# Where the last conv taps, a normalisation's Ln and the next x stand in their queues

## What was changed

Four edits. From lag 16 on the taps' sums stand in F16 (chunks 5 and 6 of it) and no longer in csb and tmp; lag 16 waits for the last reading of F16 by the mixer's normalisation, and the norm's Ln and the first two silus wait only for lag 16. On ScalarE the norm's Ln and Exp come behind the conv deviations. On VectorE 4 taps instead of 10 stand ahead of `norm_lo`, and the last 6 taps come behind `conv_half(p, 0)`. The load of x for pass 1 is issued behind block u0's successor in the ring, two blocks earlier.

```diff
--- before.py
+++ after.py
@@ -726,7 +726,7 @@
                 q.wait_ge(S['nh'], 8 * i + 8)
             if kind == 'a' and p > 1:
 
-                q.wait_ge(*conv_ready(p - 1, 7))
+                q.wait_ge(S['tap'], 60 * (p - 2) + 34)
             q.wait_ge(ps_full, full('nq', p, kind))
             h.activation(out=s[:, :n], in_=ps('nq', p, kind)[:, :n], func=AF.Ln, bias=eps[:, 0:1],
                          scale=1.0 / D).then_inc(S['nln'], 1)
@@ -833,12 +833,6 @@
             conv_z(p, c0 + 3)
             conv_sq(p, c0 + 3)
             gates('ga', p, [c0 + 1, c0 + 2])
-            if nxt is not None:
-                norm_ln('a', nxt, tmp[:, 2, :], T)
-                norm_exp('a', nxt, tmp[:, 2, :], T)
-                if nxt == NTILE:
-                    norm_ln('ah', nxt, tmph[:, 2, :], 32)
-                    norm_exp('ah', nxt, tmph[:, 2, :], 32)
             for j in range(parts('cl', p)):
                 n = 32 if j else T
                 s = tmph[:, 1, :] if j else dev[:, :]
@@ -855,6 +849,12 @@
 
                     q.wait_ge(S['nln'], at_n('ah', 0))
                 h.activation(out=dst[:, :n], in_=s[:, :n], func=AF.Copy).then_inc(S['cA'], 1)
+            if nxt is not None:
+                norm_ln('a', nxt, tmp[:, 2, :], T)
+                norm_exp('a', nxt, tmp[:, 2, :], T)
+                if nxt == NTILE:
+                    norm_ln('ah', nxt, tmph[:, 2, :], 32)
+                    norm_exp('ah', nxt, tmph[:, 2, :], 32)
             gates('ga', p, [c0 + 3])
             for c in range(c0, c0 + 4):
                 for j in range(parts('cs', p)):
@@ -864,7 +864,8 @@
                         q.wait_ge(S['cy'], at('cy', wp, wc, j if wp == p else parts('cy', wp) - 1))
                     q.wait_ge(S['ct'], at('ct', p, c, j))
                     if p > 0 and c < 2:
-                        q.wait_ge(*conv_ready(p, 6))
+
+                        q.wait_ge(S['tap'], 60 * (p - 1) + 33)
                     src = zh[:, c % 4, :] if j else zr[:, c % 4, :]
                     dst = smallh[:, c % 2, :] if j else csb[:, c % 2, :]
                     h.activation(out=dst[:, :n], in_=src[:, :n], func=AF.Silu, bias=ccol(C_GNB, l, c),
@@ -1063,7 +1064,7 @@
                 src = hglu[:, c, HG0 - lag:HG0 - lag + T]
                 col = C_TAP + (layer(p) * 2 + c - 6) * 32 + lag
                 w = consts[:, col:col + 1]
-                s = acc[c - 6]
+                old, s = acc[c - 6], acc[c - 6] if lag < 16 else F16[:, c - 1, :]
                 if lag == 0:
                     q.wait_ge(S['ab'], at('ab', p, 7, parts('ab', p) - 1))
                     if p == NTILE:
@@ -1073,16 +1074,18 @@
 
                     q.wait_ge(S['cy'], at('cy', p - 1, 7, parts('cy', p - 1) - 1))
                     q.wait_ge(S['nh'], at_n8('f' if p > NTILE else 'b', p - 1, 7))
-                    if p > 1:
-                        q.wait_ge(S['yt'], 2 * (p - 1))
                     h.tensor_scalar(out=s, in0=src, scalar1=w, scalar2=None, op0=ALU.mult).then_inc(S['tap'], 1)
                     continue
+                if lag == 16:
+
+                    q.wait_ge(S['vh'], at_b(p, 3))
                 q.wait_ge(S['tap'], 60 * (p - 1) + i - 1)
+                prev = old if lag == 16 else s
                 if lag < CW - 1:
-                    h.scalar_tensor_tensor(out=s, in0=src, scalar=w, in1=s, op0=ALU.mult,
+                    h.scalar_tensor_tensor(out=s, in0=src, scalar=w, in1=prev, op0=ALU.mult,
                                            op1=ALU.add).then_inc(S['tap'], 1)
                 else:
-                    h.scalar_tensor_tensor(out=By[:, c, :], in0=src, scalar=w, in1=s, op0=ALU.mult,
+                    h.scalar_tensor_tensor(out=By[:, c, :], in0=src, scalar=w, in1=prev, op0=ALU.mult,
                                            op1=ALU.add).then_inc(S['yt'], 1)
 
         def gated(p, stage, c, j, dst):
@@ -1234,15 +1237,16 @@
                                     op=ALU.mult).then_inc(S['mx'], 1)
                 if g == 3:
                     taps(p, 32, 38)
-            taps(p, 38, 48)
+            taps(p, 38, 42)
             if p + 1 < NP:
                 norm_lo('a', p + 1, hilo[:, 0, 0, :], hilo[:, 0, 1, :], T)
                 if p + 1 == NTILE:
                     norm_lo('ah', NTILE, hiloh[:, 0, :], hiloh[:, 1, :], 32)
             if p in (0, NTILE):
                 build(p, 1)
-            taps(p, 48, 62)
+            taps(p, 42, 56)
             conv_half(p, 0)
+            taps(p, 56, 62)
             if p + 1 < NP:
                 norm_out('a', p + 1, range(8), xt(p + 1), lambda kc: h_of(p + 1)[:, kc, :], tmp[:, 2, :], T,
                          C_NG, layer(p + 1))
@@ -1370,7 +1374,7 @@
                 h.dma_start(out=bv1_d, in_=Bvflat[:, 1024:2048]).then_inc(d_set3, 16)
                 q.wait_ge(S['st'], 16)
                 h.dma_start(out=ct1_d, in_=tmpflat[:, 0:1024]).then_inc(d_set3, 16)
-            if was == ('v0' if wp < NTILE else 'v1') and wp + 1 < NP:
+            if was == ('u0' if wp == 0 else 'v0' if wp < NTILE else 'v1') and wp + 1 < NP:
 
                 nx = wp + 1
                 if wp == 0:
```

## The computation

```python
for i in range(DEPTH):                      # DEPTH = 2, D_MODEL = 1024
    h = _rmsnorm(x, norm_g[i])
    proj = jnp.einsum('bsd,dn->bsn', h, w_in[i]) + b_in[i]
    u, v, za, ab, ab_gate, zb, g_a, g_b = jnp.split(proj, SPLIT_IDX, axis=-1)
    y_a = _spatial_gating_branch(gelu(u), gelu(v), za, ...)   # LayerNorm of v, 128x128 mixers
    # conv branch: h = ab * sigmoid(ab_gate); causal depthwise conv of width 31;
    # LayerNorm over each of 8 groups of 128 channels; silu; times silu(zb)
    y_b = _conformer_conv_branch(ab, ab_gate, zb, ...)
    merged = sigmoid(g_a) * (y_a @ w_pa[i]) + sigmoid(g_b) * (y_b @ w_pb[i])
    x = x + merged @ w_out[i]
    x = x + sigmoid(_rmsnorm(x, ple_norm_g[i]) @ w_ple_gate[i]) * (p[i] @ w_ple[i])
return _rmsnorm(x, final_g)
```

## The kernel as it stood

| what | value |
| --- | --- |
| median of 3 runs | 3293.51 us |
| profiled execution | 3301.38 us, span 3299.8 us |
| granted clock of the cores | 0.973 to 0.982 |
| TensorE busy | 3124.1 us, 95% |
| VectorE busy | 1984.9 us, 60% |
| ScalarE busy | 1564.0 us, 47% |
| chain that ended last, by engine | PE 76%, issue 7%, DMA 6%, DVE 5%, ACT 3% |
| 32 products of 128x512 (L428), undisturbed, from 1377.42 us | 7.07 us |
| ScalarE in pass 0, idle before the first square of the next x, until 170.69 us | 31.40 us |

### Its profile

The page is one execution under the profiler, slowest core; times in us unless marked ns, Lnnn a source line. Parts: engine busy times, 40 slices in busy tenths (PEclk is TensorE's granted clock), DMA queues, the critical chain, the costliest instruction groups (busy, mean ns, idle before and its releaser), DMA issues.

```text
span 3299.8 us, 55094 instructions; the slowest of 8 cores (3280.8 to 3299.8 us)
## 1 busy us (share of the span) xinstructions
PE 3124.1 (95%) x18251; PEld 1400.8 (42%) x18251; DVE 1984.9 (60%) x3303; ACT 1564.0 (47%) x2397; POOL 70.7 (2%) x106
## 2 busy tenths in 40 slices
PE   6779999999999999999999999999999999999996
PEld 2344444444444444444444444444444444444442
DVE  4234665757467574755757476575847658485664
ACT  2253453635535363454635455463544546354452
POOL 0000000000000000000000000000000000000000
PEclk9889999999999999999999999999999999999997
DMA  9989958768696886968565384655647456464641
GB/s 223 224 205 197 253 175 210 206 183 226 177 243 175 210 211 167 241 177 226 172 199 169 135 234 148 180 186 164 207 149 229 153 170 206 148 218 151 202 157 61
DMA packets 159329, 624.50 MB, mean 189 GB/s; under 512 B 18256, under 2 KB 73808, under 8 KB 103376
## 3 DMA queue, kind: packets, MB, share of 16 engines
q1 hardware_dynamic: 141040, 531.83, 51.7%
q0 software_dynamic: 18016, 89.15, 15.5%
HBM read 557.56 MB, written 90.18 MB: 196 GB/s over the span
## 4 chain that ended last, share of the span: by engine, by line
PE 76%; issue 7%; DMA 6%; DVE 5%; ACT 3%; SPq 2%; DVEq 0%; ACTq 0%; POOL 0%; POOLq 0%
PE ps L428 54%; PE ps L439 10%; PE ps L530 6%; PE ps L485 2%; DMA wring<-wscr 2%; PE ps L698 2%; DMA wring<-wts 1%; DMA xT<-xT 1%; DVE csb L1082 1%; DVE tmp L1220 1%; DMA wscr<-wring 1%; SPq L1336 1%; DVE tmp L1082 1%; ACT L731 1%; PE ps L496 1%
## 5 line engine op out<-in xcount | busy, mean ns | idle before, releaser
L428 PE MATMUL ps<-Bh,wring 128*128 128x512 bf16 x7648 | 1721.0, 382 | 40.2 <-DMA wring<-wscr 10.1
L428 PEld LDWEIGHTS ps<-Bh,wring 128*128 128x128 bf16 x7648 | 739.2, 98 | 934.9 <-issue 88.4
L428 PE MATMUL ps<-Bu,wring 128*128 128x512 bf16 x1536 | 360.3, 390 | 10.8 <-ACT gate L759 9.5
L713 ACT ACTIVATE By<-xT 128x512 bf16<-128x512 f32 x320 | 194.6, 626 | 361.4 <-DVE xT L1265 266.8
L1082 DVE SCALAR_TENSOR_TENSOR tmp<-hglu,consts_sb,tmp 128x512 f32<-128x512 bf16 x435 | 323.2, 743 | 0.2 <-issue 0.2
L1082 DVE SCALAR_TENSOR_TENSOR csb<-hglu,consts_sb,csb 128x512 f32<-128x512 bf16 x435 | 323.1, 743 | 0.0
L759 ACT ACTIVATE gate<-ps,hbin 128x512 f32<-128x512 f32 x256 | 173.3, 682 | 238.1 <-PE ps L428 237.6
L428 PEld LDWEIGHTS ps<-Bu,wring 128*128 128x128 bf16 x1536 | 150.0, 100 | 198.4 <-issue 36.5
L530 PE MATMUL ps<-wring,Bh 128*128 128x512 bf16 x1024 | 230.0, 383 | 0.0
L1094 DVE SCALAR_TENSOR_TENSOR tmp<-gate,ps 128x512 f32<-128x512 f32 x128 | 87.6, 684 | 230.1 <-PE ps L439 158.3
L996 DVE SCALAR_TENSOR_TENSOR hglu<-ps,consts_sb,gate 128x512 bf16<-128x512 f32 x128 | 95.9, 749 | 176.1 <-PE ps L428 176.1
(11 more groups left out here) (181 smaller groups left out, 2952.6 us busy)
## 6 DMA issues: line engine op xcount, KB each, us to landing
wring<-wscr SPq DMA_DIRECT2D x374, 1024.0 KB, 6.6
X<-hglu SPq DMA_DIRECT2D x240, 135.0 KB, 3.2
wscr<-wring SPq DMA_DIRECT2D x28, 1024.0 KB, 15.5
wring<-wts POOLq DMA_DIRECT2D x24, 1024.0 KB, 15.8
wscr<-wts POOLq DMA_DIRECT2D x24, 1024.0 KB, 16.1
x<-xT POOLq DMA_DIRECT2D x8, 2048.0 KB, 17.1
xT<-x SPq DMA_DIRECT2D x8, 2048.0 KB, 16.3
X<-hglu SPq DMA_DIRECT2D x240, 67.5 KB, 2.1
```

The lines of the kernel that those rows point to most:

```text
L428: ins = h.matmul(bk[:, :n], lhsT=wv[:, kc, m * 128:(m + 1) * 128], rhs=rhs, start=(kc == 0), stop=(kc == 7))
L713: h.activation(out=dst[:, kc, :n], in_=src[:, kc, :n], func=AF.Square).then_inc(S['nsq'], 1)
```

## Forecast, written ahead of the run

TensorE was taken as the bound, busy 95% of the span, its waits adding to the end. 3293.5 - 62 (removed waits) + 66 (late centring) - 13 (pass 0) = 3284 us, 8 times in 10 between 3260 and 3311.

## On the chip

The kernel now needs 0.62% more time.

The changed kernel takes 3317.97 us (median of 5 runs). Against the kernel before, timed on the same chip, the ratio is 1.0062, 95% interval 1.0049 to 1.0075: slower by some 20 us, where no change worth speaking of, or a small gain, was forecast. The profiled execution took 3307.43 us (3301.38 before), so the two traces hold only 6 us of the difference; the slowest cores are 4 and 5, with 3305.9 and 3302.8 us, while cores 0 and 6 need 3283.2 and 3282.0.

A forecast was written before the change was run, and what follows sets the result against it.

The forecast's parts named there:

- The new wait: Centring of channel 6 behind conv_half 0: TensorE waits 2.7 us in each of 15 passes for late taps; 66 us with clock.
- 1.7 us of lower clock behind it: TensorE after the centring's new wait: lower clock adds 1.7 us in each of 15 passes, within the 66 us.
- Removed waits: Half 0, TensorE's waits for split, gate and norm's bank: all taken as gone, with their lower clock together 62 us.
- all 43.6 us of three waits: Half 0: spread's wait 25.9 us, next product's wait for the gate 9.5, norm's sums bank 8.2; all gone.
- 18 us of clock: TensorE after the 13 spread waits: about 1.4 us of lower clock each, 18 us more to be won.
- x in pass 0: Pass 0, zb behind x on ScalarE: x comes some 20 us sooner, gaining 13 of 17 us despite weights on the DMA engines.

## Afterwards

### Why the prediction was wrong

The change was expected to leave 3284 us; it made the kernel 0.62% slower, 3317.97 us.

**The main cause.** The last six taps of chunks 6 and 7 now stand behind conv_half 0, and in each of 15 passes TensorE stands before the centring of chunk 6 until VectorE has done them: 39.0 us of waiting in all, with lower clock behind it. That takes back everything that the other edits give. With these taps alone put back ahead of conv_half the kernel took 3242.01 us, 1.5% below the kernel before, instead of 0.6% above it. That this balance tips to the slow side, and not to zero, comes mostly from passes 1 to 6, in which layer 1's weights are cast beside the work: with the casts left out of both kernels (layer 1 then reads layer 0's stored weights), the changed one took 3291.63 us against 3295.43. The last pass adds some 4 us, as it has the late taps and nothing to win back.

**The new wait was foreseen.** Expected were 2.7 us a pass for the centring of chunk 6 and 1.7 us of lower clock behind it, 66 us in all. The trace shows 2.57 us in most passes, 39.0 in 15, and putting the taps back was worth 2.1%, 69 us. The clock: behind the wait eight products took from 1.89 to 3.62 us, 3.1 in the median of 15 passes on 8 cores. On core 3 they took 3.62 us where the granted clock was 0.50 (641.3 to 644.7 us), that is 1.2 GHz, and 1.90 where it was 1.00 (from 648 us), that is 2.4. The Trainium skill ("TensorE: Matmul & The Clock Gate", Part 1) states these two states and that recent activity decides between them; the rows agree in the main, since slow products stand right behind the gap and the clock is back some 16 products later, but in 13 of the 120 cases eight products took 1.89 us behind the same gap.

**Removed waits: 62 us were counted, some 45 to 48 came.** The forecast took all 43.6 us of three waits as gone from the time (the spread for the split of the deviations, the product after it for the gate, a product for the bank that the norm's split frees), with 18 us of clock, 62 in all. The waits did go. By the times, though, the edits without the late taps gave 1.5% with x early and 1.4% with x put back. Two things in that term were wrong.

The clock was put at 1.4 us for each of 13 spread waits. On the slowest core of the kernel before, the eight products behind them took 1.89 us in some passes and up to 3.6 in others, 9.7 us above 1.89 in all and not 18.

And the step that failed is that a wait taken away is time won, on every core alike. In passes 9 to 14 the edits without the late taps are worth 4.5 us a pass (1167.9 to 1140.9 us for six), which over 15 passes would be 67 us. In passes 1 to 6 they are worth less: with x early 3.7 us a pass in the mean and 2.9 on the slowest core (1163.8 to 1141.4, 1166.9 to 1149.8), with x put back 1.9 and 0.6 (1163.8 to 1152.3, 1166.9 to 1163.2). The wait for the split was a wait for VectorE, which works through its taps ahead of it while TensorE stands; if TensorE had already been held up by weights, it came later to the split and waited less. So a wait for weights was paid out of it. In passes 1 to 6 of the kernel before, the core with the longest waits for weights (12.5 us) waited 1.6 us for the split and the one with the shortest (2.0 us) waited 10.8; without casts no core waited for weights and every core waited 11.2 or 11.3 for the split. The three waits come to 22.1 us in these passes without casts and to 11.7 with them, and the casts cost the kernel before nothing (ratio 1.0021 without them). Without these waits the cores also differ more: passes 1 to 6 by 7 us from core to core in the kernel before (1159.6 to 1166.9), and by 14 and 20 us in the kernels with the taps back, so what was won in the mean was not all won on the slowest core.

The changed kernel has no such room. Its new wait begins with the spread and the product ahead of it, which TensorE itself issues; the distance to the last tap did not change, and the wait is 15.9 us in passes 1 to 6 on every core, with casts and without. Waits for weights come on top: 12.0 us on core 4, where behind two of the five the granted clock was 0.58 and 0.50 (611 to 615 and 810 to 814 us), and passes 1 to 6 take 1181.1 us on that core and 1162.2 on core 6.

**x in pass 0: the gain of 13 us did not come.** x for pass 1 was to be loaded two blocks earlier, and 13 of the 17 us that TensorE waited in pass 0 for zb's silus, behind x in ScalarE's queue, were to be won. x did land earlier: ScalarE's first square of it, still behind a wait of 9.3 us, began at 150.65 us, where it began at 166.78 before (core 4 of both), and TensorE's wait went (17.1 us on the slowest core before, 12.7 on core 4). In its place TensorE waited 19.0 us for X, the shifted copies of the conv's input. Their issue stands behind stores of weights in SyncE's queue and began at 150.95 us with the early x and at 151.31 in the kernel before (core 4 of both). In the kernel before the wait for x hid that; the conv began at 183.94 us before and at 185.22 after. I had followed the wait that ended last and not the one behind it. The times to the second pass are 2 to 4 us longer with the early x in the mean of the cores (371.6 to 375.6, 371.2 to 374.6, 373.1 to 374.9), and the ratios with it put in or taken out differ by no more than their intervals.

SyncE's queue in pass 0, core 4 (start, us, what), the kernel before, then the changed one:

```profile
148.76 2.38 SPq L1352 DMA_DIRECT2D wscr<-wring  x2
151.31 27.95 SPq L1324 DMA_DIRECT2D X<-hglu  x16
```

```profile
120.89 29.90 SPq L1356 DMA_DIRECT2D wscr<-wring  x4
150.95 26.06 SPq L1328 DMA_DIRECT2D X<-hglu  x16
```

**Why the loss is on single cores.** The metric takes the slowest core. In the profiled executions the mean of the cores rose by 3.1 us, and the slowest by 16 when the two cores of the kernel before with the slow last pass are left aside. How the casts, the x of the next pass and the weights fall together differs from core to core: from 571 to 970 us the median landing of a weight block on core 4 was 8.2 us with casts and 5.6 without, that of x 29.4 and 10.3; on the other cores of the changed kernel a weight block took 6.6 to 8.5 us and x 24.2 to 28.4. The Trainium skill ("DMA: Bandwidth & Descriptors", Queues, rings and completion order) says that each engine takes packets in turn from all queues that have work for it; that landings are longer with the casts fits it, though no run here separates this from other causes. Why cores 4 and 5 lost most in the changed kernel stays open: core 1, with landings of 8.5 us, needed 1163.6 us for passes 1 to 6. Open is also how much of the 20 us is this and how much the 1 to 2 us of pass 0.

The issue and landing lines of the changed kernel with the casts (core 4, 571 to 970 us), then without:

```profile
wring<-wscr SPq DMA_DIRECT2D x50, 1024.0 KB, 8.2
wscr<-wts POOLq DMA_DIRECT2D x8, 1024.0 KB, 16.1
...
xT<-xT SPq DMA_DIRECT2D x2, 2048.0 KB, 29.4
```

```profile
wring<-wscr SPq DMA_DIRECT2D x52, 1024.0 KB, 5.6
...
xT<-xT SPq DMA_DIRECT2D x2, 2048.0 KB, 10.3
```

### What to carry to other kernels

Ask of a wait on the bounding engine what it is measured from. One for an engine that runs by its own clock shrinks when something else holds the bounding engine up, and is worth less than its row where such hold-ups exist; one that starts with an instruction of the bounding engine itself is not shortened by them (15.9 us here with and without casts) and adds to every other. Before work is moved behind a stage, compare its end with the first reader behind that stage, and before a transfer is moved ahead, look for the wait that the present one hides.

### What the runs showed of the hardware that was not expected

A gap shorter than 2 us can already be followed by the lower clock, but isn't always: in the kernel before, behind a wait of 1.87 us before the spread and one of 0.75 us after it, eight products took 1.89 us in 22 of 67 cases on the 8 cores and 2.6 to 3.6 in the others. Leaving out 24 blocks of casts, 1 MB each, made the kernel before no faster (ratio 1.0021), and the changed kernel 0.7% faster (1.0062 to 0.9992).
